# Where the key scale is applied, and the order of ScalarE's and VectorE's work, in the token mixer of a two-block network

### Which function is being tuned?

```python
proj = h @ w_in
aq, ak, av, mq, mk, mv, mo, mg = jnp.split(proj, cuts, axis=-1)
attn_out = merge_heads(dilated_attention_mixture(aq, ak, av))      # 8 heads of 64
qk = silu(depthwise_conv5(concat([mq, mk])) + conv_b)              # 1024 channels
mq, mk = jnp.split(qk, 2, axis=-1)                                 # 4 heads of 128
mk = mk * (MLSTM_HEAD_DIM ** -0.5)
gates = mg + gate_bias
# each direction (forward, backward), each head:
qk = einsum('btd,bsd->bts', qc, kc) * w_intra                      # exp(decay - m_t)
num, den = qk @ v, sum(qk)
h_out = num / maximum(abs(den), exp(-m_t))
cell = h_fwd + h_bwd
cell = cell * rsqrt(mean(cell * cell) + NORM_EPS)
mlstm_out = sigmoid(mo) * (merge_heads(cell) * mlstm_norm_gain)
out = concat([attn_out, mlstm_out]) @ w_out
```

### What was edited?

It edits the mixer of the second block alone. The key half of `conv_y` is multiplied by 128 ** -0.5 on VectorE after the Silu, `m_pair(0)` waits for that, and the multiplication of `g_em` goes. On ScalarE, several copies of weight units move ahead of other work: ahead of the copy of the gate features, ahead of the gate columns and the Silu, and ahead of each head's exponentials. On VectorE, `weights(h)` moves behind `gated_cells(h - 2)` and `cells(h - 1)`, and `conv_in(3)` moves from the fifth attention head to the sixth.

```diff
@@ -1442,7 +1442,7 @@
 
                 if h == 0:
                     pe.wait_ge(S["mo_out"], at("mo_out", L, 2))
-                    pe.wait_ge(S["conv_silu"], at("conv_silu", L))
+                    pe.wait_ge(S["k_scaled"], at("k_scaled", L))
                 else:
                     pe_hold(pe, S["m_p"], at("m_p", L, 4 * h))
                 for j in range(NT):
@@ -1536,10 +1536,10 @@
             hi_upto(act, b + 17)
             act.wait_ge(S["used"], b + 8)
             aqk_tile(1)
+            hi_upto(act, b + 18)
             act.activation(half2, scale2[:, :], ACT.Copy, scale=0.5).then_inc(S["srow_out"], 1)
             act.wait_ge(S["gates"], at("gates", L))
             act.activation(g_feat, bank[0:NG, 2, 0:T], ACT.Copy).then_inc(S["gates_out"], 1)
-            hi_upto(act, b + 18)
             act.wait_ge(S["srow"], at("srow", L))
             act.activation(s_row, bank[:, 3, 0:T], ACT.Copy).then_inc(S["srow_out"], 1)
             hi_upto(act, b + 19)
@@ -1578,12 +1578,12 @@
                            .then_inc(S["a_exp"], 1)
                     if h in (1, 2, 4, 5):
                         conv_first((0, 0, 1, 1, 2, 3)[h])
-            act.wait_ge(S["conv"], at("conv", L))
-            act.activation(conv_y[:, :, :], conv_y[:, :, :], ACT.Silu).then_inc(S["conv_silu"], 1)
+            hi_upto(act, b + 36)
             act.wait_ge(S["g_cols_turned"], at("g_cols_turned", L))
             act.activation(g_cols, bank[:, 0, 0:64].rearrange("p (m d i r) -> p m d i r", m=2, d=2, i=NT), ACT.Copy)\
                .then_inc(S["g_cols"], 1)
-            hi_upto(act, b + 36)
+            act.wait_ge(S["conv"], at("conv", L))
+            act.activation(conv_y[:, :, :], conv_y[:, :, :], ACT.Silu).then_inc(S["conv_silu"], 1)
 
             def mvo_tile(t):
                 act.activation(va[:, t, :, 0:P], group[:, t, 0:512].rearrange("p (h e) -> p h e", h=H), ACT.Identity,
@@ -1616,15 +1616,13 @@
                                    accum_out=ss[:, 2 * h + i:2 * h + i + 1]).then_inc(S["m_ss"], 1)
 
             for h in range(H):
+                hi_upto(act, b + 38 + h)
                 for d in range(2):
                     act.wait_ge(S["m_arg"], at("m_arg", L, 4 * h + 2 * d + 2))
                     act.activation(m_w[:, d, :], m_e[:, d, :], ACT.Exp).then_inc(S["m_exp"], 1)
-                if h == 0:
-                    hi_upto(act, b + 38)
                 if h:
                     forward(h - 1)
                     squares(h - 1)
-                    hi_upto(act, b + 38 + h)
             forward(H - 1)
             act.wait_ge(S["mg_turned"], at("mg_turned", L, 2))
             act.activation(mt_hi[:, 4:6, :], merged[:, 0:2, :], ACT.Copy).then_inc(S["m_hi"], 1)
@@ -1754,8 +1752,8 @@
                 if h == 4:
                     conv_in(2)
                     conv_taps(1, (3, 4))
+                if h == 5:
                     conv_in(3)
-                if h == 5:
                     conv_taps(2, (1, 2))
                 if h == 6:
                     conv_taps(2, (3, 4))
@@ -1773,6 +1771,9 @@
                                         bank[:, 2 + i, :].rearrange("p (h c) -> p h c", h=AH),
                                         a_rs[:, :, i:i + 1].broadcast_to([P, AH, DH]), ALU.mult)
             ins.then_inc(S["a_out"], 1)
+            dve.wait_ge(S["conv_silu"], at("conv_silu", L))
+            dve.tensor_scalar(conv_y[:, 4:8, :], conv_y[:, 4:8, :], float(P) ** -0.5, None, ALU.mult)\
+               .then_inc(S["k_scaled"], 1)
             lo_upto(dve, base + 36)
             for t in range(NT):
                 dve.wait_ge(S["m_hi"], at("m_hi", L, t + 1))
@@ -1844,14 +1845,12 @@
             dve.scalar_tensor_tensor(gm, gm, 1.0, rows[:, 1, 0:512].unsqueeze(1).broadcast_to([P, NT, 512]),
                                      ALU.add, ALU.mult).then_inc(S["mo_gain"], 1)
             dve.wait_ge(S["g_em"], at("g_em", L))
-            dve.tensor_scalar(g_em, g_em, float(P) ** 0.5, None, ALU.mult).then_inc(S["k_scaled"], 1)
-            dve.wait_ge(S["k_scaled"], at("k_scaled", L))
             for h in range(1, H):
                 args(h)
-                weights(h)
-                cells(h - 1)
                 if h >= 2:
                     gated_cells(h - 2)
+                cells(h - 1)
+                weights(h)
                 cell_var(h - 1)
                 lo_upto(dve, base + 36 + h)
             gated_cells(H - 2)
```

### What did one profiled run look like?

How to read it: one execution, slowest core, us unless ns; L and a number is a source line. 1 busy time by engine, 2 the same in 40 slices (tenths; PEclk the granted TensorE clock), 3 DMA queues, 4 the chain that set the end, 5 groups by cost and what they waited for, 6 DMA issues and landing times.

```text
span 2171.5 us, 27850 instructions
## 1 busy us (share of the span) xinstructions
PE 2145.2 (99%) x10882; PEld 1805.7 (83%) x10882; DVE 1314.9 (61%) x1826; ACT 1070.7 (49%) x1540; POOL 70.9 (3%) x107
## 2 busy tenths in 40 slices
PE   8999999999999999999999999999999999999998
PEld 7888999888888899988878888878888888877887
DVE  6556766555655676665575566675556556666554
ACT  5444554444544455454454456554445445665443
POOL 0000010000000001000000000010000000001000
PEclk9999999999999999999999999999999999999999
DMA  7766754766666575566666656337666665534663
GB/s 241 235 191 181 209 176 138 220 187 191 195 191 186 169 228 158 166 214 191 185 191 197 185 174 190 117 98 222 186 191 197 187 191 170 166 117 147 188 188 98
DMA packets 313654, 393.65 MB, mean 181 GB/s; under 512 B 17796, under 2 KB 272020, under 8 KB 313524
## 3 DMA queue, kind: packets, MB, share of 16 engines
q1 hardware_dynamic: 308832, 375.52, 57.4%
q0 software_dynamic: 4528, 16.29, 2.3%
q10 hardware_dynamic: 164, 0.06, 0.0%
HBM read 390.75 MB, written 1.05 MB: 180 GB/s over the span
## 4 chain that ended last, share of the span: by engine, by line
PE 94%; DVE 3%; ACT 1%; issue 1%; POOL 0%; DMA 0%; SPq 0%; POOLq 0%; DVEq 0%; ACTq 0%
PE bank L307 26%; PE bank L309 25%; PE bank L308 25%; PE bank L301 4%; PE bank L302 4%; PE bank L303 4%; PE bank L433 2%; PE bank L446 1%; PE bank L1375 1%; DVE w_lo L291 1%; ACT w_hi L284 1%; PE bank L909 1%; PE bank L1396 0%; PE bank L1452 0%; PE bank L1385 0%
## 5 line engine op out<-in xcount | busy, mean ns | idle before, releaser
L291 DVE TENSOR_TENSOR w_lo<-stage,w_hi 128x1024 fp32r<-128x1024 f32 x711 | 865.6, 1224 | 665.1 <-ACT w_hi L284 664.3
L284 ACT ACTIVATE w_hi<-stage 128x1024 fp32r<-128x1024 f32 x711 | 747.6, 1058 | 715.4 <-PE bank L309 575.7
L307 PE MATMUL bank<-w_hi,xt_hi 128*128 128x512 f32 x1760 | 699.4, 397 | 0.6 <-DVE xt_lo L753 0.4
L309 PE MATMUL bank<-w_hi,xt_lo 128*128 128x512 f32 x1760 | 687.1, 390 | 0.0
L308 PE MATMUL bank<-w_lo,xt_hi 128*128 128x512 f32 x1760 | 686.0, 390 | 0.0
L309 PEld LDWEIGHTS bank<-w_hi,xt_lo 128*128 128x128 f32 x1760 | 330.6, 188 | 70.6
L307 PEld LDWEIGHTS bank<-w_hi,xt_hi 128*128 128x128 f32 x1760 | 330.9, 188 | 69.2 <-issue 3.6
L308 PEld LDWEIGHTS bank<-w_lo,xt_hi 128*128 128x128 f32 x1760 | 331.3, 188 | 64.5
L307 PE MATMUL bank<-w_hi,mt_hi 128*128 128x512 f32 x768 | 303.9, 396 | 3.9 <-DVE mt_lo L1866 1.9
L309 PE MATMUL bank<-w_hi,mt_lo 128*128 128x512 f32 x768 | 299.7, 390 | 0.0
L308 PE MATMUL bank<-w_lo,mt_hi 128*128 128x512 f32 x768 | 299.0, 389 | 0.0
(11 more groups left out here) (264 smaller groups left out, 1417.8 us busy)
## 6 DMA issues: line engine op xcount, KB each, us to landing
stage<-in_ffn_w SPq DMA_DIRECT2D x352, 256.0 KB, 3.3
stage<-in_ffn_w_in SPq DMA_DIRECT2D x352, 256.0 KB, 3.3
stage<-in_ffn_w SPq DMA_DIRECT2D x88, 512.0 KB, 3.7
stage<-in_ffn_w_out SPq DMA_DIRECT2D x88, 512.0 KB, 3.7
stage<-in_w_in SPq DMA_DIRECT2D x80, 512.0 KB, 4.4
stage<-in_mix_w_in SPq DMA_DIRECT2D x56, 512.0 KB, 4.3
stage<-in_w_out SPq DMA_DIRECT2D x16, 512.0 KB, 4.5
stage<-in_mix_w_out SPq DMA_DIRECT2D x16, 512.0 KB, 3.3
```

The source lines that it names most:

```text
L284: act.activation(w_hi[:, u % RING, :], stage[:, u % STAGED, :], ACT.Copy).then_inc(S["hi_ready"], 1)
L291: dve.tensor_tensor(w_lo[:, u % RING, :], stage[:, u % STAGED, :], f32(w_hi[:, u % RING, :]), ALU.subtract).then_inc(S["lo_ready"], 1)
L307: pe.matmul(o, m_hi, hi, start=first, stop=False)
L309: return pe.matmul(o, m_lo, hi, start=False, stop=last)
```

### What were the times without the change?

| | |
|---|---|
| time, median of 3 runs | 2173.99 us (2173.28 to 2174.42) |
| time of the profiled execution | 2173.28 us |
| span of its profile | 2171.5 us |
| TensorE matmuls busy | 2145.2 us, 99% |
| VectorE busy | 1314.9 us, 61% |
| ScalarE busy | 1070.7 us, 49% |
| chain that ended last | TensorE 94%, VectorE 3%, ScalarE 1%, issue 1% |
| TensorE's granted clock | 9 tenths or more in all 40 slices |
| busy in 1402 to 1445 us (43 us, end of the mixer) | TensorE 38.65, VectorE 31.18, ScalarE 23.47 us |
| the same in 1947 to 1990 us (second layer) | TensorE 38.51, VectorE 33.74, ScalarE 23.28 us |

### What did the forecast say?

TensorE, busy for 99% of the span, sets the time. Per layer 3.0 + 1.6 - 0.1 + 0.8 + 0.2 = 5.5 us, for two 11 us: 2185 us, 8 times in 10 between 2178 and 2191.

### What happened to the run time?

New time over old: 1.0067, so slower.

| | before | changed |
|---|---|---|
| time, median of 5 runs | 2174.42 us (2173.28 to 2175.29) | 2188.81 us (2186.26 to 2193.22) |
| ratio to before | | 1.0067, 95% interval 1.0052 to 1.0082 |
| time of the profiled execution, span | 2173.28, 2171.5 us | 2188.38, 2186.6 us |
| TensorE matmuls busy | 2145.2 us | 2150.4 us |
| VectorE, ScalarE busy | 1314.9, 1070.7 us | 1314.8, 1070.1 us |

The change makes the kernel 14.4 us slower. VectorE and ScalarE are busy for as long as before; TensorE waits more, and it is also "busy" for 5.2 us longer with the same 10882 matmuls. The mixer's second pass comes 527 us after the first in the kernel before (its second query-key pair starts at 1412.85 and at 1939.88 us), not some 545 us, so the second of the two 43 us windows ahead of the prediction lies later in its pass than the first and the two aren't to be compared.

What follows compares the result with a forecast made beforehand.

Steps and rivals of the forecast that it cites:

- Start of the cells: Mixer, head 0: later Silu and value copies, two weight copies before the exponentials; weights end near 1415.7 us, 3.0 us lost.
- 0.1 us given back: Mixer, each layer: an earlier a_out was to give back about 0.1 us.
- Weights behind the cells in the later heads: Heads 1 to 3: cells(h - 1) precede the weights TensorE's next pair awaits; 0.3, 0.8 and 0.5 us, 1.6 in sum.
- Gate features: Mixer's start: a weight copy of about 1.0 us goes ahead of the gate features; about 0.8 us lost.
- The later conv_in(3): Mixer, each layer: moving conv_in(3) later may cost 0.2 us.
- The scaling itself: Mixer: scaling four key tiles, with one tiny operation on g_em removed; neither weighs much, no size given.

### Why the prediction of a slower kernel was right, and which of its terms were not

The prediction was 2185 us, 11 us slower than 2174; the kernel took 2188.81 us, 14.4 us slower (ratio 1.0067, interval 1.0052 to 1.0082). The time lies inside the stated range of 2178 to 2191 us. The mechanism was right, waits of TensorE for results that ScalarE and VectorE now bring later. That the waits by themselves came out so near the forecast (11.9 us with the clock's fall kept off) was partly luck, as two terms missed in opposite directions, and a term for the clock was missing.

**The main cause.** TensorE does nearly all the work on the chain that sets the end, and its second query-key pair waits for the first head's weights, for which ScalarE must first take the exponentials. The change puts two weight copies of together 1.99 us in front of these, in a place where before there was no slack: the weights had ended at 1412.70 us and the pair had begun at 1412.85. TensorE now waits 2.1 us there in each of the two passes, the largest new wait. With the exponentials alone put back in front, the wait was 0.2 us and the kernel took 2182.46 us, 6.3 us less than the changed kernel. The same order put alone into the kernel before cost 3.5 us (ratio 1.0017, interval 1.0008 to 1.0026). The difference of the two has two sources: with the rest of the change the wait is longer (2.1 instead of 1.6 us), and it brings the clock down.

**What the prediction left out: the clock.** Having stood idle for 2.10 us, TensorE had a granted clock of 0.50 in the first pass of the profile, the lower of its two levels (1.2 GHz); a pair took 2.04 instead of 1.10 us, and the stretch to the next pair 9.86 us instead of the 6.62 us of the other pass. With nine spare matmuls in the wait, in the same order otherwise, the clock held, and the kernel took 2185.71 us, 3.1 us less. The clock's means bear this out: eight of ten executions with the wait empty have 0.996 to 0.998, none of nine with it filled is under 0.999. So the waits alone cost about 12 us and the idling's after-effect about 3 us on top. The Trainium skill, page "TensorE: Matmul & The Clock Gate", section "Part 1: The HAM clock gate", has the gate pass either 4 or 8 of every 8 pulses and sets this by how busy the engine has been recently; the trace agrees, with 0.50 and 1.00. The fall is not certain at this length of wait. In the second pass the same wait of 2.11 us left the clock alone, in two of the changed kernel's six executions the mean clock was 0.999, and with one convolution step put back it fell in both passes. That goes with the wider spread of the changed kernel, 2186.3 to 2193.2 us against 2173.3 to 2175.3 before.

**Step by step, for one pass.** A reader can take the sizes from where an instruction starts before and after; TensorE entered the first pass 0.4 us earlier than before.

- *Start of the cells, predicted 3.0 us with 0.1 us given back, right in sum.* The prediction followed it through both queues: the Silu behind the weight copies, the value copies behind it, the copies ahead of the exponentials. The second pair started 4.8 us later (1412.85 to 1417.62), 5.2 us with the 0.4 us; 1.5 us of that come from the later conv_in(3) and 0.7 us from the gate features, both below, and 3.0 us are left. What is given back is in them: the old wait of 0.4 us for the attention output went, where 0.1 us had been counted. A wait of 0.7 us of the first pair for the values, which was given no size of its own, is in them too. The table load ahead of the Silu moved with it at its 1.28 us; the Trainium skill, page "ScalarE: Activation LUTs", section "What ACT_TABLE_LOAD costs", has about 1283 ns for the load, and the trace agrees.
- *Weights behind the cells in the later heads, predicted 1.6 us, too large: 0.9 us.* Later pairs waited 0.2 and 0.5 us longer, and the products waited 0.2 us less for a cell. With the weights put back ahead of the cells, the clock's fall kept off in both kernels, the stretch from the second pair to the last transposes was 0.9 us shorter in a pass; the times differ by 1.4 us for both passes, within their intervals. The reason given was sound: the value products behind the pair need both cells and weights, so only the pair itself is delayed.
- *Gate features, predicted 0.8 us, right.* The transposes came 0.3 us later in a pass entered 0.4 us earlier: 0.7 us.
- *The later conv_in(3), the last of four scalings of the convolution's input, predicted 0.2 us, far too small: 1.5 us.* No reason stood beside the 0.2 us. In the changed kernel VectorE first computes a weight unit, for which it stood idle 1.60 us until ScalarE's copy and then worked 1.22 us, and then the sixth head's masks, while TensorE had only one projection half left that didn't need the result. conv_in started at 1379.75 instead of 1375.90 us. With conv_in alone put back this wait was gone and the kernel took 2186.21 us, 2.6 us less.
- *The scaling itself, predicted to weigh nothing, right.* Alone in the kernel before, it gave a ratio of 1.0002 (0.9993 to 1.0011). It took 0.69 us, in time that VectorE had free; in the changed kernel it ended at 1409.89 us, 0.5 us ahead of the pair that needs it. The Trainium skill, page "VectorE: DVE Perf Modes", section "The perf-mode tier table", has 1227 ns for a float32 tensor_scalar of 2048 elements from SBUF; half of that, an estimate of 0.61 us for the 1024 elements here, is a little under the 0.69 us of the trace.

The waits thus come to 6.0 us in the second pass (TensorE's last transposes were 9.0 us late in the first pass and 15.0 us late in the second), where 5.5 us had been predicted: one term too small by 1.3 us, one too large by 0.7 us, mostly cancelling. In the first pass the clock's 3.2 us come on top.

**What stays open.** Why the clock fell in one pass and not in the other after the same wait was not tried. The Silu's move behind the weight copies was not undone by itself, nor was the weight copy ahead of the gate features. With the exponentials put back in front, the second pair's wait shrank by 1.9 of the 3.0 us; that the other 1.1 us belong to the Silu's move, with the pair's new 0.7 us wait for the values, is read from the timeline only.

### What carries over to other kernels?

When one engine sets the time and another's queue is reordered, look for the place where the first takes a result with no slack. There copies moved ahead cost most of their length (a wait of 1.6 us for 1.99 us of copies, alone in the kernel before); the copies of the later heads, moved in the same way, cost nothing, as their results had time to spare. Follow every engine's queue up to the moved operation, with the weight work that stands between and what this itself waits for, as a move by "one head" can be four microseconds. A wait of TensorE of some two microseconds cost more than itself here, so look at the granted clock behind each new wait, and for some microseconds further on, and fill a wait with spare matmuls to tell the two apart. The mean clock of every execution, beside its time, shows how often the fall comes.

### What was unexpected in the hardware?

After 2.10 us of idling TensorE ran about 6.9 us with a granted clock near half (0.51 over 1417.6 to 1424.5 us), while the same idle time 536 us later had no such effect. With 1.6 us of idling none of ten executions had a mean clock under 0.999, so none had as long a fall. With conv_in(3) put back, after the same 2.10 us, the clock stayed at 1.00 for the next 2 us of full work (1416.5 to 1418.5 us) and only then fell, to 0.59 and 0.55 over the next two stretches of 2 us. That happened in both passes, and the missing clock came to 1.7 us in each.
